# Cache pages with sixteen neighbouring tokens on a partition, gathered two rows at a time

### What does this kernel compute?

```python
k_past = ck[page_table].reshape(DB, past, H, Dh)     # 16 pages of 128 tokens, 16 heads of 64
v_past = cv[page_table].reshape(DB, past, H, Dh)
lf_past = clogf[page_table].reshape(DB, past, H)     # log forget gates of the cached tokens
cum_past = jnp.cumsum(lf_past, axis=1)
s = q . k / 8 + cum_new - cum_past                   # so each cached token carries the sum of the gates after it
o = softmax(s) @ v
```

### Which lines change?

A partition now holds sixteen neighbouring tokens of one page (`SPAN`), eight partitions a page (`SUBS`): partition p has tokens 16 (p mod 8) and up of page p / 8. So one "page" of the ring is now the n-th token of every partition, and two of them are 8 KB in a row of the cache: `gather_pages` issues 16 indirect DMAs (`DOUBLES` for keys, as many for values) of 128 rows of 8 KB into a ring of three double buffers. The gates are gathered in the same layout, 1 KB a partition, so PE's transposes, the copy out of PSUM and one of the two products go; the sum over later tokens of a partition is made by DVE's four levels, and one product of 16 columns adds the totals of later partitions. The levels now stand ahead of query tile 4 on DVE, and PE waits for `total_up` between tiles 4 and 5. The lists of pages for each p are even.

```diff
-PAGES_AT = {1: range(0, 6), 2: range(6, 11), 3: range(11, 16)}
-VALUE_PAGES_AT = {5: range(16, 22), 6: range(22, 27), 7: range(27, 32)}
-GATHER_AT = {0: range(0, 6), 2: range(11, 16), 3: range(16, 22), 5: range(22, 27), 6: range(27, 32)}
-GATHER_EARLY_AT = {2: range(6, 11)}
+PAGES_AT = {1: range(0, 6), 2: range(6, 10), 3: range(10, 16)}
+VALUE_PAGES_AT = {5: range(16, 22), 6: range(22, 28), 7: range(28, 32)}
+GATHER_AT = {0: range(0, 3), 2: range(5, 8), 3: range(8, 11), 5: range(11, 14), 6: range(14, 16)}
+GATHER_EARLY_AT = {2: range(3, 5)}
...
 # PE
                 queries(0)
-                pe.wait_ge(lfp_in, 16)
-                pe.wait_ge(k_up, 2)
-                for h in range(H):
-                    ins = pe.transpose(bank(4, h * NPG, (h + 1) * NPG), lf_rows[:, :].rearrange("g (s h) -> g s h", h=H)[:, :, h],
-                                       sq_c[0:NPG, IDENT, 0:NPG])
-                ins.then_inc(lfp_mm, 1)
                 queries(1)
-                pe.wait_ge(lfp_up, 1)
-                mm(bank(6, 0, 256), sq_c[:, LATER, :], lfp_all)
-                mm(bank(6, 256, 512), ones, lfp_all).then_inc(suffix_mm, 1)
                 queries(2)
                 queries(3)
                 queries(4)
+                pe.wait_ge(total_up, 1)
+                mm(bank(6, 0, H), sq_c[:, LATER, :], total[:, :]).then_inc(suffix_mm, 1)
                 queries(5)
...
 # DVE
-                fused(rows[:, :], pg_t[:, :], float(PAGE), slot_t[:, :], ALU.mult, ALU.add).then_inc(rows_done, 1)
+                fused(rows[:, 0:DOUBLES], pg_t[:, 0:DOUBLES], float(PAGE // 2), slot_t[:, 0:DOUBLES], ALU.mult, ALU.add)
+                fused(rows[:, DOUBLES:], pg_t[:, DOUBLES:], float(SUBS), slot_t[:, DOUBLES:], ALU.mult, ALU.add).then_inc(rows_done, 1)
...
-                dve.wait_ge(lfp_mm, 1)
-                dve.tensor_copy(lfp[:, :, :], bank(4, 0, NPG * H).rearrange("p (h g) -> p g h", g=NPG)).then_inc(lfp_up, 1)
                 queries(1)
...
                 queries(2)
                 queries(3)
-                dve.wait_ge(suffix_mm, 1)
-                totals = bank(6, 256, 512).rearrange("p (g h) -> p g h", h=H)
-                then(dve.tensor_copy(later[0][:, 0:NPG - 1, :], totals[:, 1:NPG, :]))
-                queries(4)
+                dve.wait_ge(lfp_in, 16)
+                then(dve.tensor_copy(later[0][:, 0:SPAN - 1, :], lfp[:, 1:SPAN, :]))
                 for level in range(4):
                     a, b = later[level % 2], later[(level + 1) % 2]
-                    then(plus(b[:, 0:NPG, :], a[:, 0:NPG, :], a[:, 1 << level:NPG + (1 << level), :]))
+                    then(plus(b[:, 0:SPAN, :], a[:, 0:SPAN, :], a[:, 1 << level:SPAN + (1 << level), :]))
+                plus(total[:, :], later[0][:, 0, :], lfp[:, 0, :]).then_inc(total_up, 1)
+                queries(4)
                 queries(5)
-                then(plus(zbias[:, :, :], later[0][:, 0:NPG, :], bank(6, 0, 256).rearrange("p (g h) -> p g h", h=H)))
+                dve.wait_ge(suffix_mm, 1)
+                then(plus(zbias[:, :, :], later[0][:, 0:SPAN, :], bank(6, 0, H).unsqueeze(1).broadcast_to([P, SPAN, H])))
...
-                            pages(PAGES_AT[3][3:])
+                            pages(PAGES_AT[3][4:])
...
 # POOL
+                def gather_pages(doubles):
+                    for m in doubles:
+                        s, freed = m % (PRING // 2), 2 * m - PRING + 2
+                        if m == 0:
+                            gp.wait_ge(zbias_done, 1)
+                        if freed > NPG:
+                            gp.wait_ge(vp_mm, freed - NPG)
+                        elif freed > 0:
+                            gp.wait_ge(page_up, freed)
+                        gather(pages_t[:, 2 * s:2 * s + 2, :].rearrange("p a d -> p (a d)"), cache_k if m < DOUBLES else cache_v,
+                               m % DOUBLES, page_in[s])
...
-                gp.dma_start(page_col[:, :], page_col_in).then_inc(small_in, 16)
...
-                gp.indirect_dma_start(out=lf_rows[:, :], out_offset=None, in_=cache_logf,
-                                      in_offset=bass.IndirectOffsetOnAxis(ap=page_col[:, 0:1], axis=0)).then_inc(lfp_in, 16)
+                gather(lfp[:, :, :].rearrange("p t h -> p (t h)"), cache_logf, DOUBLES, lfp_in)
```

More of the change, by code:

```diff
@@ L49 @@
 IDENT, ONES, TRI, LATER, HEADS, NSQ = range(6)
-NSMALL = 8
+NSMALL = 7
 WIDE = 60
-ROWS_OF_PAGE = PAGE * H
+SUBS = P // NPG
+SPAN = PAGE // SUBS
+DOUBLES = SPAN // 2
 PICK = 2 * PAIRS
@@ L138, in build_program @@
     picks_in = inp("picks", [P, NPICK])
[L139 to L144, removed]
+    pages_in = inp("pages", [P, DOUBLES + 1], I32)
+    slot_in = inp("slot_no", [P, DOUBLES + 1], I32)
+    cache_k = inp("cache_k", [POOL * PAGE // 2, 2 * D])
+    cache_v = inp("cache_v", [POOL * PAGE // 2, 2 * D])
+    cache_logf = inp("cache_logf", [POOL * SUBS, SPAN * H])
     y_out = outp("y", [P, KT, OWN + 1])
@@ L186, in build_program @@
             x_f = sb("x_f", [P, XRING, T], F32, alias)
-            with ExitStack() as again:
-                lf_rows = sb("lf_rows", [NPG, ROWS_OF_PAGE], F32, again)
             x_sq = sb("x_sq", [P, 2, T], F32, alias)
             acc = sb("acc", [P, T], F32, alias)
-            lfp = sb("lfp", [P, NPG, H], F32, alias)
+            lfp = sb("lfp", [P, SPAN, H], F32, alias)
             bf_t = sb("bf_t", [P, H], F32, alias)
@@ L197, in build_program @@
             g_n = sb("g_n", [P, NGATE, H], F32, alias)
-            later = [sb(f"later{i}", [P, 2 * NPG, H], F32, alias) for i in range(2)]
+            later = [sb(f"later{i}", [P, 2 * SPAN, H], F32, alias) for i in range(2)]
         scores = sb("scores", [P, 2, 2, NB, NQ], F32, one)
@@ L225, in build_program @@
         ncum = sb("ncum", [P, NB, H], F32, one)
[L226 to L229, removed]
+        total = sb("total", [P, H], F32, one)
+        pg_t = sb("pg_t", [P, DOUBLES + 1], I32, one)
+        slot_t = sb("slot_t", [P, DOUBLES + 1], I32, one)
+        rows = sb("rows", [P, DOUBLES + 1], I32, one)
         fs = sb("fs", [P, 16, PAIRS], F32, one)
@@ L299, in build_program @@
         f_up, gate_up, gate_exp, gate_w, gate_ln, lf_done = sems("f_up gate_up gate_exp gate_w gate_ln lf_done")
-        cum_mm, ncum_done, suffix_mm, zbias_done, lfp_mm, lfp_up = sems("cum_mm ncum_done suffix_mm zbias_done lfp_mm lfp_up")
+        cum_mm, ncum_done, total_up, suffix_mm, zbias_done = sems("cum_mm ncum_done total_up suffix_mm zbias_done")
         rows_done = sem("rows_done")
@@ L310, in build_program @@
         p_exp, p_half, p_sum, e_mm, o_up = sems("p_exp p_half p_sum e_mm o_up")
-        page_in = [sem(f"page_in{s}") for s in range(PRING)]
+        page_in = [sem(f"page_in{s}") for s in range(PRING // 2)]
         page_mul, page_up = sems("page_mul page_up")
@@ L332, in values_bank, with page_ready @@
             return bank(VALUES_BANK[n], 0, width)
+        def page_ready(engine, n):
+            m = n // 2
+            engine.wait_ge(page_in[m % (PRING // 2)], 16 * (m // (PRING // 2) + 1))
         def split3(ap):
@@ L539, in value_pages @@
                     for n in ns:
-                        pe.wait_ge(page_in[n % PRING], 16 * (n // PRING + 1))
+                        page_ready(pe, n)
                         for half in range(2):
@@ L626, in _ @@
                 mm(PS[0:2, 6 * BANK + WIDE * NB:6 * BANK + WIDE * NB + 2], acc[:, SAMPLE:T], ones[:, 0:2]).then_inc(ss_mm, 1)
-                lfp_all = lfp[:, :, :].rearrange("p g h -> p (g h)")
                 for b in range(NB):
@@ L1154, in _ @@
                       vecs[:, :, G_MIX0:G_MIX0 + 1].broadcast_to([P, KT, QUARTER])).then_inc(h_last_up, 1)
-                dve.memset(later[0][:, NPG - 1:2 * NPG, :], 0.0)
-                then(dve.memset(later[1][:, NPG:2 * NPG, :], 0.0))
+                dve.memset(later[0][:, SPAN - 1:2 * SPAN, :], 0.0)
+                then(dve.memset(later[1][:, SPAN:2 * SPAN, :], 0.0))
                 sample_row(0)
@@ L1354, in _ @@
                     if p > 1:
-                        pages(PAGES_AT.get(p, ())[:3 if p == 3 else None])
+                        pages(PAGES_AT.get(p, ())[:4 if p == 3 else None])
                     if p == PAIRS - 2:
@@ L1462, in low, with gather @@
                     gp.tensor_tensor(lo, raw, hi.bitcast(F32), ALU.subtract).then_inc(w_low, 1)
-                def gather(out, table, page, signal):
+                def gather(out, table, column, signal):
                     gp.indirect_dma_start(out=out, out_offset=None, in_=table,
[L1466 to L1472, removed]
-                            gp.wait_ge(zbias_done, 1)
[L1474 to L1478, removed]
+                                          in_offset=bass.IndirectOffsetOnAxis(ap=rows[:, column:column + 1], axis=0)).then_inc(signal, 16)
+                def gather_pages(doubles):
+                    for m in doubles:
+                        s, freed = m % (PRING // 2), 2 * m - PRING + 2
```

(22 more changed lines are left out.)

### What does the profiler show before the change?

The page is one execution under the profiler, slowest core; times in us unless marked ns, Lnnn a source line. Parts: engine busy times, 40 slices in busy tenths (PEclk is TensorE's granted clock), DMA queues, the critical chain, the costliest instruction groups (busy, mean ns, idle before and its releaser), DMA issues.

```text
span 640.1 us, 12786 instructions; the slowest of 8 cores (626.8 to 640.1 us)
## 1 busy us (share of the span) xinstructions
PE 607.3 (95%) x5177; PEld 582.4 (91%) x5177; DVE 228.4 (36%) x393; ACT 96.7 (15%) x151; POOL 144.9 (23%) x100
## 2 busy tenths in 40 slices
PE   4889998989989999999999999999999999999995
PEld 4889897888889898989989999999999999999994
DVE  3923333966464554344742101011432410101013
ACT  4922210113020312021211000000100010000002
POOL 0340064989981470502200000000000000000000
PEclk9989999979998999999999999999999999999998
DMA  7970362063252224422999999999699879999100
GB/s 200 287 252 9 92 197 116 6 202 120 83 169 103 72 86 158 165 71 65 331 332 348 367 314 296 295 296 292 237 295 298 281 249 302 290 294 297 62 2 33
DMA packets 27785, 127.47 MB, mean 199 GB/s; under 512 B 3376, under 2 KB 10352, under 8 KB 15808
## 3 DMA queue, kind: packets, MB, share of 16 engines
q1 hardware_dynamic: 20160, 107.64, 51.8%
q0 software_dynamic: 4976, 17.34, 8.1%
q10 hardware_dynamic: 2592, 1.66, 0.8%
HBM read 125.02 MB, written 1.62 MB: 198 GB/s over the span
## 4 chain that ended last, share of the span: by engine, by line
PE 82%; DVE 6%; DMA 3%; issue 2%; another core or an unknown queue 2%; POOL 1%; ACT 1%; SPq 1%; DVEq 0%; POOLq 0%; ACTq 0%
PE PS L421 82%; DMA keep_t_sb<-keep 2%; DMA proj_raw_sb<-w_all 1%; DVE scores_sb L1053 1%; DVE tmax_sb L1230 1%; DVE scores_sb L1056 1%; DVE x_res_sb L1053 1%; DVE z_sb L1059 1%; SPq L384 1%; PE PS L566 1%; POOL psum_t_sb L1495 0%; DVE h_f_sb L1050 0%; POOLq L354 0%; SPq L397 0%
## 5 line engine op out<-in xcount | busy, mean ns | idle before, releaser
L421 PE MATMUL PS<-h_f_sb,w_raw_sb 128*128 128x131 f32 (+1 forms) x1312 | 151.6, 276 | 1.8 <-DVE h_f_sb L1050 1.8
L421 PEld LDWEIGHTS PS<-h_f_sb,w_raw_sb 128*128 128x128 f32 x1312 | 148.7, 191 | 3.2 <-issue 2.8
L1050 DVE TENSOR_TENSOR gu_sb<-PS,rb_sb 128x524 f32<-128x524 f32 (+1 forms) x22 | 15.4, 700 | 170.8 <-PE PS L421 170.8
L421 PE MATMUL PS<-v_hi_sb,h_hi_sb 128*128 128x256 f32 (+1 forms) x256 | 74.8, 292 | 0.0
L421 PE MATMUL PS<-act_f_sb,w_raw_sb 128*128 128x129 f32 (+1 forms) x640 | 74.4, 275 | 0.0
L421 PE MATMUL PS<-v_hi_sb,h_lo_sb 128*128 128x256 f32 (+1 forms) x256 | 73.0, 285 | 0.0
L421 PEld LDWEIGHTS PS<-act_f_sb,w_raw_sb 128*128 128x128 f32 x640 | 72.9, 191 | 0.0
L421 PE MATMUL PS<-proj_lo_sb,h_hi_sb 128*128 128x256 f32 (+1 forms) x256 | 72.8, 285 | 0.0
L421 PE MATMUL PS<-h_hi_sb,k_hi_sb 128*128 128x342 f32 x192 | 46.4, 350 | 9.8 <-DVE h_lo_sb L1062 9.7
L421 PE MATMUL PS<-h_f_sb,proj_raw_sb 128*128 128x131 f32 (+1 forms) x480 | 55.1, 275 | 0.0
L421 PEld LDWEIGHTS PS<-h_f_sb,proj_raw_sb 128*128 128x128 f32 x480 | 54.3, 191 | 0.0
(11 more groups left out here) (181 smaller groups left out, 667.4 us busy)
## 6 DMA issues: line engine op xcount, KB each, us to landing
w_raw_sb<-w_all SPq DMA_DIRECT2D x62, 1024.0 KB, 5.6
proj_raw_sb<-w_all SPq DMA_DIRECT2D x32, 1024.0 KB, 5.7
x_f_sb<-xt SPq DMA_DIRECT2D x7, 513.0 KB, 9.8
w_early_sb<-w_all SPq DMA_DIRECT2D x2, 1024.0 KB, 10.0
proj_raw_sb<-w_all SPq DMA_DIRECT2D x2, 512.0 KB, 9.9
proj_raw_sb<-w_all SPq DMA_DIRECT2D x4, 192.0 KB, 9.3
x_res_sb<-xres SPq DMA_DIRECT2D x1, 528.0 KB, 12.4
k<-k_t_sb ACTq DMA_DIRECT2D x8, 65.0 KB, 2.7
```

The lines of the kernel that those rows point to most:

```text
L421: return pe.matmul(out, lhs, rhs, start=start, stop=stop, skip_group_check=True)
L1050: return dve.tensor_tensor(out, a, b, ALU.mult)
```

### How long did it take before?

| | |
|---|---|
| median of 3 runs | 638.39 us (637.17 to 644.68) |
| the profiled execution's own time | 641.7 us |
| its span, slowest core (core 3) | 640.1 us |
| spans of all cores | 626.8 to 640.1 us |
| PE busy | 607.3 us, 95% of the span |
| DVE busy | 228.4 us, 36% |
| POOL busy | 144.9 us, 23% |
| ACT busy | 96.7 us, 15% |
| indirect page gathers | 32, in POOL's queue of 4976 packets and 17.34 MB |

### What was predicted before the run?

The prediction took TensorE (PE) as the bound, busy 607.3 of 640.1 us. Its terms, 2.3 + 2.8 - 0.3 - 1.0 = +3.8 us on the 638.4 us median, gave 642.2, forecast as 642 us, range 634 to 648.

### Did it help?

The edit saved 0.57% of the run time.

The changed kernel takes 636.25 us (median of 20 runs) beside 642.17 for the kernel before in as many: a ratio of 0.9943, 95% interval 0.992 to 0.9966. It is 0.6% faster, 3.7 us by the ratio, which leaves disturbed runs out; 3.8 us slower was forecast. The time lies in the range, but its side was missed. The profiled execution took 636.49 us, where that of before took 641.7.

What follows compares the result with a forecast made beforehand.

Steps and rivals of the forecast that it cites:

- The gate stage: PE from 71 to 92 us: 3.5 us of work removed, 5.85 us wait for the token total added; +2.3 us.
- the clock: Behind PE's new gap in the gate stage: a granted clock near 0.50 for some 5 us; +2.8 us.
- The start: Before query tile 0: the page-column DMA and one POOL issue go, shortening PE's wait of 1.74 us; -0.3 us.
- The page gathers: Head pairs: fewer gathers, so earlier POOL weight sums shorten PE's 2.40 us wait at 161.46; -1.0 us (0 to -2.4).
- rival B: Page bursts: DVE's 3.24 us wait at 95.40 and PE's 2.40 at 161.46 both go; 637.6 us, chance 0.12.
- Rival A: Gate stage: levels not blocked or PE's gap short, PE resuming before 83.75 us; -3.05 us, 635.3 us, chance 0.18.

Runs made afterwards that it cites:

- e2_early: The changed kernel with DVE's copy, four levels and total moved ahead of the gates, to about 54 us; ratio 0.9802 to the kernel before.
- e8_extra: `e2_early` with three more gathers of 1 KB rows behind each burst, into a spare tile nobody reads; ratio 0.9912 to the kernel before.
- e4_halves: `e2_early` with each page gather split over two halves of the partitions, 32 gathers with rows of 8 KB; ratio 0.9937 to the kernel before.

### Why the prediction missed

- **The gate stage, +2.3 us, and the clock, +2.8: right as a sum.** PE's gap was forecast from 80.25 to 86.1; it ran to 85.88, 5.25 us long. The four levels took 5.93 us beside POOL's 5.11. The granted clock was 0.50 behind it on core 0, and on all eight cores the stretch grew by 3.7 to 5.1 us (5.1 forecast). `e2_early` shows the price: without the gap the stretch loses 3.6 us. So on core 0 the wait cost 5.25 - 3.6 = 1.7 us and the rest, 3.4, is the clock's; that one was 0.6 too high and the other 0.6 too low is luck. The Trainium skill (SBUF — State Buffer, Who interferes with whom) has the later of two such operations blocked until the other ends, and the levels agree: two of them take 2.38 and 2.39 us beside POOL's two instructions (the third and the fourth; the prediction, whose last is level 3, named the second and the third).
- **The start, -0.3 us: not seen.** PE waits 2.08 us for the same transfer, not 1.74, and reaches query tile 0 at 71.37, not 71.25. It is 0.1 us.
- **The page gathers, -1.0 us (0 to -2.4): the step that failed.** It measured -10.4 on the cores that end last. What the gathers cost POOL was about right: a gather of 8 KB rows costs POOL 0.94 + 0.30 us as forecast, and the wait for a pair's first pages grew, from 0.74 to 2.95 us. But the step counted on POOL's earlier weight sums to shorten PE's wait of 2.40 us at 161.46, and that wait stood behind a stop of DVE, 2.86 us at 160.89. Where no core stopped, on die 1, nothing of POOL's saving shows: cores 4 to 7 take 226.9 to 229.7 us over the head pairs before and 225.8 to 229.0 after. The -10.4 is the stops of die 0, which the sum left to rival B but for that one wait.
- **Rival B had the mechanism and half the size.** It let the outside waits go for 3.24 + 2.40 us, from two rows of core 3, with a chance of 0.12; what fewer gathers removed was 10.4. The whole loop of core 3 against a core of the other die, 236.7 - 226.9 = 9.8 us, was in the trace of before, and so were the two dies, 7.2 us apart. Its reason, a transfer behind page packets, is not borne out: a quarter of the bytes and fewer packets left the stops as they were.
- **Rival A's number is luck.** Its -3.05 us is nearest to the -3.7 measured, but its condition failed: two levels were blocked, and PE resumed at 85.88 us, not before 83.75. That the time lies in the range says as little: +5.1 came as forecast and met -10.4 where -1.0 stood.
- **The Trainium skill (DMA: Bandwidth & Descriptors, Measured)** advises larger transfers. Here larger gathers did pay, but by their number in a burst: in `e8_extra` the page gathers are as large as after the change, and the stops are there.

What the engines wait for in a stop is open. DVE, ACT and POOL have all shown it, with no event of their core that ends it, and PE has gaps on such cores in which it waits for nothing that the profile shows (the longest 3.4 us, in `e4_halves`). The Trainium skill (Runtime: NRT & Kernel Launch, Instruction fetch mechanics) says that engines get their instructions in blocks of 16 KiB by a DMA queue of their own. The trace has two queues of instructions (43 packets, 0.70 MB, and 14 packets, 0.11 MB). But in the stretch with two stops on core 3 before it shows gathers alone, so a late block isn't shown. The queues from 91 to 99 us:

```profile
DMA packets 678, 2.50 MB, mean 312 GB/s; under 512 B 68, under 2 KB 68, under 8 KB 678
q0 software_dynamic: 678, 2.50, 91.8%
```

Why one die stops and the other doesn't, whether four gathers in a row are too many, and whether the issues in a row matter or the gathers that are under way at once, is open as well.

### What carries over to other kernels?

Compare the cores with each other, stretch by stretch, before you price a change: work that is equal on eight cores and takes 9.8 us longer on some is a term of its own, and it counts in full when they end last. When GpSimd issues indirect gathers back to back, keep the bursts short with fewer and larger gathers (three in a row showed no stop here, five and six did); a pause put into a burst takes the stops away too, but GpSimd is then late for its own work. Before a two-input operation of VectorE is moved, look at what GpSimd runs there: the same four levels cost PE 5.25 us in one place and nothing in another.

### What did the hardware show that was not expected?

A burst of five or six indirect gathers, about 1.2 us apart, goes with stops of 1 to 8 us on VectorE and ScalarE of the four cores of one die, and gaps of up to 3.4 us on TensorE, whatever each gather moves (128 rows of 1 KB, 4 KB, or 64 rows of 8 KB); bursts of three do not. The stops put that die 6.7 to 8.3 us behind the other. Which die it is went with the chip: die 0 on the first two chips of the experiments; on the third, die 1 stops in `e8_extra`, and the kernel before has die 1 behind there in 16 of 19 executions.
